# A decoder layer on eight cores: fewer filling and zero products ahead of the first matrix products, and the mean square taken sooner

## The chip, the cores and the metric

The kernel runs on the 8 cores of one Trainium2 chip; cores 0 to 3 are one die, 4 to 7 the other. The metric is the device time of the slowest core in microseconds, median of the runs. TensorE (PE) multiplies matrices, VectorE (DVE) and ScalarE (ACT) work on elements, GpSimd (POOL) does small helpers here, and SyncE (SP) issues nearly all loads.

## The reference, cut to what matters

One layer over 512 tokens of width 1024, in float32: a SwiGLU feed-forward block, a mixer of attentions, and a second feed-forward block, each behind an RMS norm that is modulated by a conditioning vector.

```python
mod = silu(c) @ w_ada + b_ada
sh1, sc1, gt1, sh2, sc2, gt2, sh3, sc3, gt3 = split(mod, 9)
u = rms_norm(h, g_ffn1) * (1 + sc1) + sh1
h = h + 0.5 * gt1 * ((silu(u @ w1_gate) * (u @ w1_up)) @ w1_down)      # D_FF = 2816
u = modulate(h, g_mix, sh2, sc2)
h = h + gt2 * hybrid_mixer(u, ...)
u = modulate(h, g_ffn2, sh3, sc3)
h = h + 0.5 * gt3 * swiglu(u, w2_gate, w2_up, w2_down)
return rms_norm(h, g_final)
```

## The kernel before

Every core computes the first feed-forward block for all 512 tokens, with x kept transposed: eight tiles `hT[:, t]` of 128 features by 512 tokens. Later the core's own 64 tokens go through the mixer's queries and the second block, whose weights stream through 16 slots. Only the opening is touched by the change.

**Split products.** Each operand of the first block is split into a rounded part ("hi") and its residue ("lo"); a product is three: hi x hi, lo weight x hi, hi weight x lo (`split_terms`). ScalarE rounds (`split_hi`), VectorE takes the residue (`split_lo`).

**The opening.** ScalarE squares the eight tiles of x as they land, and VectorE adds them into `sum1`, counted by `s_sum1`. TensorE sums the columns (`bank_ss1`), VectorE turns this into the mean square (`norm_mean`), GpSimd raises it to the power -1/2, and TensorE spreads the result over the partitions (`bank_bc1`). Meanwhile VectorE reduces the columns of `w_ada`, one 128x1024 tile at a time (`ada(i)`, the modulation tiles), which give the shift and the gain of each feature tile (`mod1`). `first_y(t)` multiplies x by gain and root, ScalarE adds the shift and rounds (`u_hi`), `first_low(t)` takes the residue (`u_lo`).

**Filling products.** Where TensorE would wait in the opening it multiplies the identity by itself (`keep_busy`): `WARM[0]` times at first, `WARM_STEPS[n]` times once `s_sum1` has reached n, `WARM[1]` times behind the column sums and `WARM[2]` times behind the broadcast. They write bank 3, which nobody reads before it is started anew.

**The first four feature groups.** Groups are 256 hidden columns wide (two halves s). The first four halves are done slice by slice: for each feature tile kt ("slice kt", kt = 0 to 7) 24 products add to eight banks, ordered by split term j, then half f, then gate or up. Slice kt waits for the rounded weights, for `u_hi`, for the residue of the weights (j = 1) and for `u_lo` (j = 2). For kt < `SOFT` a product with a zero weight and two columns follows each of the 24. The last slice goes bank by bank and lets ScalarE's SiLU start. From group 2 on, `gate_up(g, s)` takes all of a half's slices in turn; it waits for the residue of its weights and for the SiLU that frees its bank, which is the third SiLU of the opening.

**Order on the queues.** SP loads x in four parts, then for each kt two modulation tiles (eight buffers: tile i waits until tile i - 8 is used), slice kt of the weights (five buffers: slice kt waits until TensorE has done slice kt - 5, `s_step`), and for kt = 4 and 5 the halves of group 2. ScalarE works in the order `u_hi(t)`, rounding of slice t + 1, and at the end rounding of slice 7, rounding of group 2's first half, `u_hi(7)`, rounding of its second half. VectorE goes `first_y(t)`, residue of slice t, `first_low(t)`, two modulation tiles, `mod1(t + 1)`; behind the loop stand the two residues of group 2, and only then the product of SiLU and up (`hidden`) that the third SiLU waits for.

Of the kernel before, what the change touches and what calls it, by code (L numbers as in the profile page):

```python
# [33 lines left out]
QT = T // P  # L34
# [38 lines left out]
FIRST_W = FIRST * 2 * P  # L73
SLICES = 5
SOFT = 1
WARM = (12, 5, 6)
WARM_STEPS = {2: 4, 4: 4, 6: 3}
K_TILES = ["kc", "vc", "ks", "kw", "kb"]
KTS = len(K_TILES)
CH = 512  # L80
# [54 lines left out]
def split_terms(hi_a, lo_a, hi_b, lo_b):  # L135
    return ((hi_a, hi_b), (lo_a, hi_b), (hi_a, lo_b))
# [184 lines left out]
def norm_mean(k, total, mean, done):  # L321
    k.nc.vector.tensor_scalar(mean, total, 1.0 / D, RMS_EPS, ALU.mult, ALU.add).then_inc(done, 1)
# [44 lines left out]
def build(nc, a):  # L367
    with ExitStack() as ctx:
        k = allocate(nc, ctx)
# [12 lines left out]
        s_sq1, s_ss1, s_chain1, s_rstd1, s_bc1 = (S(f"n1_{x}") for x in ("sq", "sums", "chain", "rstd", "bc"))  # L382
# [3 lines left out]
        bank_ss1, bank_bc1 = bank[7], bank[6]  # L386
# [72 lines left out]
        def gu_bank(g, s, part):  # L459

            return bank[(4 if g == 1 else 0) + part * 2 + s]
# [28 lines left out]
        with nc.Block() as block:  # L490
# [356 lines left out]
            def _(dve):  # L847
                V = nc.vector

                def ada(i):  # L850

                    tile = ADA_ORDER[i]
                    dve.wait_ge(s_ada_raw[i % ADA_BUFS], 16 * (i // ADA_BUFS + 1))
                    V.scalar_tensor_tensor(ada_weights(i), ada_weights(i), 1.0, k.cbc[:, :], ALU.mult, ALU.mult,  # L854
                                           accum_out=k.mod_raw[:, tile:tile + 1]).then_inc(s_ada_used, 1)
# [60 lines left out]
                for t in range(1, DT):  # L916
                    dve.wait_ge(s_sq1, t + 1)
                    if t > 1:
                        dve.wait_ge(s_sum1, t - 1)
                    V.tensor_tensor(k.sum1[:, :], k.sum1[:, :] if t > 1 else k.sq1[:, 0], k.sq1[:, t % 4], ALU.add)\  # L920
                        .then_inc(s_sum1, 1)
                dve.wait_ge(s_csil, 2)
                ada(0)
                dve.wait_ge(s_ss1, 1)
                norm_mean(k, bank_ss1[:, 0:QT], k.mean[:, :], s_chain1)
                ada(1)
                dve.wait_ge(s_vec, 16)
                V.scalar_tensor_tensor(k.gain[:, 0], k.vec[:, DT:2 * DT], 1.0, k.vec[:, V_G:V_G + DT], ALU.add, ALU.mult)\
# [261 lines left out]
            def _(pe):  # L1190
                M = nc.tensor.matmul

                def gate_up(g, s, kts, parts=(0, 1)):
                    _, hi, lo = gu_parts(g, s)
                    for part in parts:
                        out = gu_bank(g, s, part)[:, :]
                        for kt in kts:
                            for j, (w, x) in enumerate(split_terms(hi[:, part, kt], lo[:, part, kt],
                                                                   k.uh[:, kt], k.ul[:, kt])):
                                mm = M(out, w, x, start=(kt == 0 and j == 0), stop=(kt == DT - 1 and j == 2))  # L1200
                        if kts[-1] == DT - 1:
                            mm.then_inc((s_gate, s_up)[part][s], 1)

                def down(g):
                    _, hi, lo = dn_parts(g)
                    pe.wait_ge(s_dn_lo, g * 2 + 2)
                    for s in range(2):
                        pe.wait_ge(s_hid_lo[s], g + 1)
                    for m in range(DT):
                        if g or m >= 4:  # L1210
                            pe.wait_ge(s_bank, g * DT + m - 3)
                        elif m == 0:
                            pe.wait_ge(s_hid[0], 2)
                            pe.wait_ge(s_hid[1], 2)
                        w = slice(m * P, (m + 1) * P)
                        for s in range(2):
                            x = g % 2 * 2 + s
                            for j, (l, r) in enumerate(split_terms(hi[:, s, w], lo[:, s, w], k.hidh[:, x], k.hidl[:, x])):
                                mm = M(bank[4 + m % 4][:, :], l, r, start=(s == 0 and j == 0), stop=(s == 1 and j == 2))  # L1219
                        mm.then_inc(s_dn_mm, 1)  # L1220

                def down_last(half, m):
                    _, hi, lo = k.dn_last
                    u, cols, w = half * DT + m, tokens_of(half), slice(m * P, (m + 1) * P)
                    if u == 0:
                        pe.wait_ge(s_dn_lo, GLAST * 2 + 2)
                        for s in range(2):
                            pe.wait_ge(s_hid_lo[s], GROUPS)
                    if u < 4:
                        pe.wait_ge(s_bank, GLAST * DT + u - 3)  # L1230
                    elif u >= len(LAST_BANKS):
                        pe.wait_ge(s_bank, GLAST * DT + u - len(LAST_BANKS) + 1)
                    for s in range(2):
                        x = GLAST % 2 * 2 + s
                        for j, (l, r) in enumerate(split_terms(hi[:, s, w], lo[:, s, w], k.hidh[:, x, cols],
                                                               k.hidl[:, x, cols])):
                            mm = M(bank[LAST_BANKS[u % len(LAST_BANKS)]][:, 0:HT], l, r, start=(s == 0 and j == 0),  # L1237
                                   stop=(s == 1 and j == 2))
                    mm.then_inc(s_dn_mm, 1)
# [9 lines left out]
                def keep_busy(n):  # L1249
                    for _ in range(n):  # L1250
                        M(bank[3][:, 0:P], k.idF[:, :], k.idF[:, :], start=True, stop=True)  # L1251
                keep_busy(WARM[0])
                for added, n in WARM_STEPS.items():
                    pe.wait_ge(s_sum1, added)
# [5 lines left out]
                mm.then_inc(s_ss1, 1)  # L1260
                keep_busy(WARM[1])
                pe.wait_ge(s_rstd1, 1)
# [3 lines left out]
                mm.then_inc(s_bc1, 1)  # L1266
                keep_busy(WARM[2])
                pe.wait_ge(s_csil, 2)
                pe.wait_ge(s_ones, 4)
                for kt in range(DT - 1):  # L1270
                    _, hi, lo = (x[:, kt % SLICES] for x in k.first)
                    for j in range(3):
                        if j == 0:
                            pe.wait_ge(s_slice_hi, kt + 1)
                            pe.wait_ge(s_uh1, kt + 1)
                        elif j == 1:
                            pe.wait_ge(s_slice_lo, kt + 1)
                        else:
                            pe.wait_ge(s_ul1, kt + 1)
                        for f in range(FIRST):  # L1280
                            if kt == 0 and j == 0 and f == 2:
                                pe.wait_ge(s_rms1, 1)
                            for part in range(2):
                                w, x = split_terms(hi[:, f, part], lo[:, f, part], k.uh[:, kt], k.ul[:, kt])[j]
                                mm = M(gu_bank(f // 2, f % 2, part)[:, :], w, x, start=(kt == 0 and j == 0), stop=False)  # L1285
                                if kt < SOFT:
                                    mm = M(gu_bank(f // 2, f % 2, part)[:, 0:2], k.zeros[:, :], x[:, 0:2], start=False,
                                           stop=False)
                    mm.then_inc(s_step, 1)
# [378 lines left out]
```

## Time and profile before

| What | us |
|---|---|
| median of 3 runs | 581.86 |
| lowest and highest run | 581.45, 597.1 |
| the profiled execution | 579.86 |
| its span on the slowest core (core 2) | 578.1 |
| spans of cores 0 to 7 | 573.9, 577.5, 578.1, 574.1, 571.9, 576.5, 577.8, 573.4 |
| one modulation tile on VectorE, mean | 1.22 |

The page gives each engine's busy share, the span in 40 slices, the chain of work that ended last, and the costliest groups of instructions. All times are from the start of the core's span. The time of the profiled execution is taken around the span, so it is a little longer. A matmul's duration in the rows is longer than the distance between two starts, since products overlap in the array; rates are read from starts. A row "x8" merges eight instructions that follow each other. One 128x128 float32 filling product leaves two records.

### The profile page before, as it was taken

Reading aid. Unit: us, or ns where it says so; the run is one execution under the profiler, and the core shown is the slowest. Engines: PE = TensorE matmul, PEld = TensorE weight load, DVE = VectorE, ACT = ScalarE, POOL = GpSimd, SP = SyncE. Lnnn points to the kernel's source line nnn. Section 1 sums busy time; section 2 is a strip of 40 time slices with the busy share of each in tenths; the row PEclk is TensorE's granted clock in tenths of the full one; section 3 lists DMA queues with packets and bytes.
Section 4 is the critical chain, followed back from the end, with each engine's and each line's share of the span. In section 5 each row is a group of like instructions: output and inputs, shape, how many; then the busy total and the mean of one; then the engine's idle time right before and its main releaser. Section 6 shows DMA issues by size and latency. Waiting matters only on the chain.

```text
span 578.1 us, 6909 instructions; the slowest of 8 cores (571.9 to 578.1 us)
## 1 busy us (share of the span) xinstructions
PE 554.3 (96%) x2828; PEld 413.3 (72%) x2828; DVE 328.1 (57%) x529; ACT 178.8 (31%) x276; POOL 23.9 (4%) x32
## 2 busy tenths in 40 slices
PE   6999999999999999999999999999999999799995
PEld 4888888887887878788888888899878443333342
DVE  3799894897567575757677668475532730110001
ACT  4322721223112222312221333436513773201011
POOL 0100000000000000000000000053200000100001
PEclk9899999999999999999999999999999999989998
DMA  8999949476665849266363663436199999999991
GB/s 217 340 336 327 317 150 302 176 218 219 185 233 207 285 181 325 112 200 237 111 253 110 254 219 136 155 146 242 50 311 368 322 342 334 339 337 339 341 354 50
DMA packets 28433, 139.90 MB, mean 242 GB/s; under 512 B 4337, under 2 KB 4721, under 8 KB 18418
## 3 DMA queue, kind: packets, MB, share of 16 engines
q1 hardware_dynamic: 28112, 139.34, 70.5%
q8 instruction: 22, 0.36, 0.3%
q10 hardware_dynamic: 290, 0.13, 0.1%
q14 instruction: 9, 0.07, 0.1%
HBM read 139.19 MB, written 0.26 MB: 241 GB/s over the span
## 4 chain that ended last, share of the span: by engine, by line
PE 79%; DMA 8%; DVE 5%; ACT 4%; issue 2%; POOL 1%; POOLq 0%; ACTq 0%; DVEq 0%
PE bank L1200 26%; PE bank L1362 15%; PE bank L1219 14%; PE bank L1285 7%; DMA f_raw_gu<-in_gu 7%; PE bank L1327 5%; PE bank L1355 2%; PE bank L1237 2%; PE bank L1251 2%; DMA identF<-in_ident 1%; ACT f_hi_gu L360 1%; PE bank L1299 1%; PE bank L1467 1%; DVE minus_max L1095 1%; DVE f_hid L903 1%
## 5 line engine op out<-in xcount | busy, mean ns | idle before, releaser
L1200 PE MATMUL bank<-u_hi,f_hi_gu 128*128 128x512 f32 x288 | 112.0, 389 | 0.0
L1200 PE MATMUL bank<-u_hi,f_lo_gu 128*128 128x512 f32 x288 | 112.0, 389 | 0.0
L1200 PE MATMUL bank<-u_lo,f_hi_gu 128*128 128x512 f32 x288 | 112.0, 389 | 0.0
L914 DVE SCALAR_TENSOR_TENSOR hT<-bank,gate,hT 128x512 f32<-128x512 f32 x80 | 57.5, 747 | 24.8 <-PE bank L1219 24.7
L1362 PE MATMUL bank<-stream_slot,u_own 128*64 128x512 f32 (+1 forms) x288 | 63.4, 589 | 1.0 <-DVE u_own L1174 1.0
L1200 PEld LDWEIGHTS bank<-u_hi,f_hi_gu 128*128 128x128 f32 x288 | 54.1, 188 | 11.3
L1200 PEld LDWEIGHTS bank<-u_hi,f_lo_gu 128*128 128x128 f32 x288 | 54.1, 188 | 11.2
L1200 PEld LDWEIGHTS bank<-u_lo,f_hi_gu 128*128 128x128 f32 x288 | 54.1, 188 | 11.2
L1219 PE MATMUL bank<-f_hid_hi,f_hi_dn 128*128 128x512 f32 x144 | 56.6, 393 | 3.5 <-DVE hT L914 3.4
L1219 PE MATMUL bank<-f_hid_hi,f_lo_dn 128*128 128x512 f32 x144 | 56.1, 389 | 0.0
L1219 PE MATMUL bank<-f_hid_lo,f_hi_dn 128*128 128x512 f32 x144 | 56.0, 389 | 0.0
L854 DVE SCALAR_TENSOR_TENSOR ada_extra<-ada_extra,c_broadcast 128x1024 f32<-128x1024 f32 x36 | 42.7, 1220 | 16.7 <-DMA ada_extra<-in_w_ada 16.6
L364 DVE TENSOR_TENSOR f_lo_gu<-f_raw_gu,f_hi_gu 128x2048 fp32r<-128x2048 f32 x18 | 41.1, 2286 | 16.5 <-ACT f_hi_gu L360 16.4
L360 ACT ACTIVATE f_hi_gu<-f_raw_gu 128x2048 fp32r<-128x2048 f32 x18 | 34.5, 1916 | 49.1 <-DMA f_raw_gu<-in_gu 49.0
L854 DVE SCALAR_TENSOR_TENSOR ada_ring<-ada_ring,c_broadcast 128x1024 f32<-128x1024 f32 x36 | 42.6, 1220 | 9.9 <-DMA ada_ring<-in_w_ada 9.9
L1362 PEld LDWEIGHTS bank<-stream_slot,u_own 128*64 128x64 f32 x288 | 20.4, 141 | 37.1 <-issue 34.5
L666 ACT ACTIVATE f_sil<-bank 128x512 f32<-128x512 f32 x22 | 13.1, 597 | 101.1 <-PE bank L1200 99.0
L670 ACT ACTIVATE f_hid_hi<-f_hid 128x512 fp32r<-128x512 f32 x22 | 13.8, 631 | 73.3 <-DVE f_hid L903 60.8
L1219 PEld LDWEIGHTS bank<-f_hid_hi,f_hi_dn 128*128 128x128 f32 x144 | 27.0, 188 | 11.2 <-DVE hT L914 5.6
L1182 DVE TENSOR_TENSOR f_hid<-f_sil,bank 64x512 f32<-64x512 f32 (+1 forms) x6 | 3.9, 645 | 53.1 <-ACT f_sil L838 53.1
L1219 PEld LDWEIGHTS bank<-f_hid_lo,f_hi_dn 128*128 128x128 f32 x144 | 27.0, 188 | 5.7
L1219 PEld LDWEIGHTS bank<-f_hid_hi,f_lo_dn 128*128 128x128 f32 x144 | 27.0, 188 | 5.4
(237 smaller groups left out, 759.7 us busy)
## 6 DMA issues: line engine op xcount, KB each, us to landing
stream_slot<-in_stream SPq DMA_DIRECT2D x57, 1024.0 KB, 12.5
ada_ring<-in_w_ada SPq DMA_DIRECT2D x36, 512.0 KB, 11.5
ada_extra<-in_w_ada SPq DMA_DIRECT2D x36, 512.0 KB, 12.6
f_raw_gu<-in_gu SPq DMA_DIRECT2D x18, 1024.0 KB, 7.1
f_raw_dn<-in_dn SPq DMA_DIRECT2D x18, 512.0 KB, 6.2
f_raw_first<-in_gu_first SPq DMA_DIRECT2D x8, 512.0 KB, 16.6
hT<-in_xT SPq DMA_DIRECT2D x4, 512.0 KB, 8.3
k_w_raw<-in_wk SPq DMA_DIRECT2D x1, 1536.0 KB, 10.5
```

The costliest lines, as they stand in the source:

```text
L360: k.nc.scalar.activation(hi, raw, ACT.Copy).then_inc(done, 1)
L364: builder.tensor_tensor(lo, raw, hi.bitcast(F32), ALU.subtract).then_inc(done, 1)
L666: A.activation(k.sil[:, s], gu_bank(g, s, 0)[:, :], ACT.Silu).then_inc(s_sil[s], 1)
L670: A.activation(k.hidh[:, g % 2 * 2 + s], k.hid[:, s], ACT.Copy).then_inc(s_hid_hi[s], 1)
L854: V.scalar_tensor_tensor(ada_weights(i), ada_weights(i), 1.0, k.cbc[:, :], ALU.mult, ALU.mult, accum_out=k.mod_raw[:, tile:tile + 1]).then ...
L914: V.scalar_tensor_tensor(k.hT[:, m], bank[4 + m % 4][:, :], k.gate[:, 0, m:m + 1], k.hT[:, m], ALU.mult, ALU.add).then_inc(s_bank, 1)
L1200: mm = M(out, w, x, start=(kt == 0 and j == 0), stop=(kt == DT - 1 and j == 2))
L1219: mm = M(bank[4 + m % 4][:, :], l, r, start=(s == 0 and j == 0), stop=(s == 1 and j == 2))
L1237: mm = M(bank[LAST_BANKS[u % len(LAST_BANKS)]][:, 0:HT], l, r, start=(s == 0 and j == 0), stop=(s == 1 and j == 2))
L1285: mm = M(gu_bank(f // 2, f % 2, part)[:, :], w, x, start=(kt == 0 and j == 0), stop=False)
L1327: mm = M(bank[i if i < 2 else i + 2][:, start:start + cols.stop - cols.start], w, x, start=(kt == 0 and j == 0), stop=(kt == DT - 1 and j ...
L1362: mm = M(out[h * OWN:(h + 1) * OWN, 0:n], x, w[:, h * n:(h + 1) * n], start=first, stop=last, skip_group_check=True)
```

## The change

Three edits. `WARM` and `WARM_STEPS` take fewer filling products ahead of the column sums: 12 becomes 2, the second step's 4 becomes 3, the third step's 3 becomes 1. VectorE takes the mean square ahead of modulation tile 0 instead of behind it. In slice 0 the zero products follow only the eight products of the first split term.

```diff
-WARM = (12, 5, 6)
-WARM_STEPS = {2: 4, 4: 4, 6: 3}
+WARM = (2, 5, 6)
+WARM_STEPS = {2: 4, 4: 3, 6: 1}
...
+                dve.wait_ge(s_ss1, 1)
+                norm_mean(k, bank_ss1[:, 0:QT], k.mean[:, :], s_chain1)
                 dve.wait_ge(s_csil, 2)
                 ada(0)
-                dve.wait_ge(s_ss1, 1)
-                norm_mean(k, bank_ss1[:, 0:QT], k.mean[:, :], s_chain1)
                 ada(1)
...
-                                if kt < SOFT:
+                                if kt < SOFT and j == 0:
                                     mm = M(gu_bank(f // 2, f % 2, part)[:, 0:2], k.zeros[:, :], x[:, 0:2], start=False,
                                            stop=False)
```

## Rows read from the trace of the kernel before

**Rows 1.** The page's busy times: engine, busy us, share of span, instructions.

```profile
PE 554.3 (96%) x2828; PEld 413.3 (72%) x2828; DVE 328.1 (57%) x529; ACT 178.8 (31%) x276; POOL 23.9 (4%) x32
```

**Rows 2.** Spans of the cores and their mean granted TensorE clock.

```profile
core 1: 577.5 us, clock 0.987
core 2: 578.1 us, clock 0.986
...
core 6: 577.8 us, clock 0.989
```

**Rows 3.** The chain of waits, core 2: start us, us, what.

```profile
31.59 32.77 PE bank L1285 x144
```

**Rows 4.** Timeline of core 2's opening: start, us, engine, line, operation [idle before].

```profile
9.27 7.08 PE L1251 MATMUL bank<-identF 128*128 128x128 f32 x46 [2.61 <-DMA identF<-in_ident]
12.97 1.49 DVE L920 TENSOR_TENSOR sq_sum<-sq_sum,sq 128x512 f32<-128x512 f32 x2 [0.19 <-ACT sq L643]
16.19 0.95 PE L1258 MATMUL bank<-ones,sq_sum 128*128 128x1 f32 x8
17.18 0.16 DVE L322 TENSOR_SCALAR mean_square<-bank 128x4 f32<-128x4 f32 x1 [1.25 <-PE bank L1258]
18.67 0.21 DVE L862 SCALAR_TENSOR_TENSOR gain<-mod_raw,vec,gain 128x1 f32<-128x1 f32 x1
19.41 1.88 PE L1264 MATMUL bank<-identF,rstd 128*128 128x128 f32 x8 [1.04 <-POOL rstd L329]
23.29 0.48 PE L1285 MATMUL bank<-u_hi,f_hi_first 128*128 128x512 f32 x1
23.63 0.47 PE L1285 MATMUL bank<-u_hi,f_hi_first 128*128 128x512 f32 x1
```

**Rows 5.** Single microseconds of core 2: busy by engine, granted clock, DMA share, GB/s.

```profile
19.00:20.00 1.00, 0.59 (x3) 0.60 (x4) 0.00 (x0) 0.27 (x1) 0.35 (x1) 0.83 1.07 356
22.00:23.00 1.00, 1.00 (x7) 1.00 (x7) 1.00 (x2) 0.82 (x2) 0.00 (x0) 0.50 1.04 397
23.00:24.00 1.00, 1.00 (x9) 0.91 (x8) 1.00 (x3) 0.89 (x2) 0.00 (x0) 0.97 0.99 348
```

**Rows 6.** Timeline of core 2 around slice 7 and group 2.

```profile
58.36 1.06 ACT L360 ACTIVATE f_hi_first<-f_raw_first 128x1024 fp32r<-128x1024 f32 x1 [3.36 <-DMA f_raw_first<-in_gu_first]
61.87 0.75 DVE L879 SCALAR_TENSOR_TENSOR u_lo<-y,mod,u_hi 128x512 fp32r<-128x512 f32 x1 [1.02 <-ACT u_hi L674]
64.20 0.39 PE L1299 MATMUL bank<-u_hi,f_hi_first 128*128 128x512 f32 x1
68.20 0.58 ACT L666 ACTIVATE f_sil<-bank 128x512 f32<-128x512 f32 x1
69.64 0.39 PE L1200 MATMUL bank<-u_hi,f_hi_gu 128*128 128x512 f32 x1
```

**Rows 7.** The same on core 6.

```profile
57.08 0.71 ACT L674 ACTIVATE u_hi<-y,mod 128x512 fp32r<-128x512 f32 x1
64.48 0.75 DVE L879 SCALAR_TENSOR_TENSOR u_lo<-y,mod,u_hi 128x512 fp32r<-128x512 f32 x1 [0.85 <-ACT u_hi L674]
65.38 0.47 PE L1299 MATMUL bank<-u_hi,f_hi_first 128*128 128x512 f32 x1 [0.77 <-DVE u_lo L879]
71.54 0.47 PE L1200 MATMUL bank<-u_hi,f_hi_gu 128*128 128x512 f32 x1 [0.43 <-ACT f_sil L666]
```

**Rows 8.** The same on core 1.

```profile
68.79 0.58 ACT L666 ACTIVATE f_sil<-bank 128x512 f32<-128x512 f32 x1
69.61 0.40 PE L1200 MATMUL bank<-u_hi,f_hi_gu 128*128 128x512 f32 x1
```

**Rows 9.** Core 2: SP's issue of slice 7, and the stretch in which it lands.

```profile
42.64 0.33 SPq L501 DMA_DIRECT2D f_raw_first<-in_gu_first  x1
...
52.00:60.00 8.00, 8.00 (x37) 6.64 (x36) 7.65 (x15) 3.31 (x4) 0.00 (x0) 1.00 0.98 317
```

**Rows 10.** Timeline of core 2: the longest wait between the first block's down products.

```profile
175.50 0.50 PE L1219 MATMUL bank<-f_hid_hi,f_hi_dn 128*128 128x512 f32 x1 [1.36 <-DVE hT L914]
```

## The prediction

> **What bounds the kernel now.** I read the busy shares first: TensorE is busy 96% of the span [rows 1], so a gain has to be a TensorE gain or a shorter wait of TensorE. The spans of the cores come next, since the time is that of the slowest core: cores 2, 6 and 1 stand at 578.1, 577.8 and 577.5 us, and no other is above 576.5 [rows 2]. The profiled execution took 579.86 us, 1.76 above its longest span and 2.00 below the median of the three runs, 581.86; what I work out as a difference I subtract from that median.
>
> The chain of waits shows the opening products as one unbroken block, 144 in 32.77 us or 0.2276 each [rows 3]. In the timeline of core 2 [rows 4] the norm comes before them: the last two additions of squares end at 14.46, the filling products run until about 16.35 (23 of them, two records each, from 9.27), only then come the eight column sums (16.19), the mean on VectorE (17.18), the broadcast of the root (19.41) and the first product (23.29). So the fillers hold the sums back by some 1.7 us, and the first product is late. Yet the question is which wait ends last further on. Slice 7 of the weights is rounded at 58.36, when its load lands; that releases u_lo at 61.87, and by way of two residues of 2048 columns on VectorE the third SiLU, 68.20 to 68.79. TensorE begins slice 7 at 64.20 and group 2 at 69.64 [rows 6]. Slack is thus 1.43 us at the first (64.20 less 62.62, less 0.15 of signalling) and 0.70 at the second (69.64 less 68.79 and 0.15). The 0.15 is core 6's: u_lo ends at 65.23 there, the product starts at 65.38. Core 6 has no slack at all: TensorE waits for u_lo and again for the SiLU [rows 7]. Core 1 has 0.09 (69.61 less 69.37 and 0.15) [rows 8]. So slice 7 and the SiLU ahead of group 2 are a wall that a gain in the opening runs into.
>
> **The parts.** *Zero products.* With one, a pair takes 0.34 us (23.29 to 23.63) [rows 4]; alone a product takes 0.2276 [rows 3]. One zero product is 0.112 us; 8 of 24 stay, 16 go: 1.8 us of TensorE's path in slice 0.
>
> *Filling products.* The diff takes 10 ahead of the first step and 1 and 2 in the steps, 13 of 23. Thirteen at 2 x 0.154 us (7.08 us over 46 records [rows 4]) are 4.0 us, of which only what lies beyond the last addition counts: 16.19 less 14.46 = 1.7. Against it stands the clock: ten fillers with waits between them may leave the array at its lower level. The eight records of the sums take 0.95 us, so 1.9 at half the clock, and the mean comes at 15.5 to 16.5, 0.7 to 1.7 us earlier; the low clock at the broadcast and the last six fillers is what core 2 already has (0.50) [rows 5].
>
> *The mean ahead of the first modulation tile.* VectorE now waits for the sums with both tiles behind it. From the mean to the end of the gain are 1.70 us now (17.18 to 18.88) with one tile in it; a second one of 1.22 makes 2.9. The broadcast ends 4.1 us after the mean (21.29), at full clock half of its 1.88 sooner, 3.2: the tiles hide under it, cost 0. If that cover went, each late microsecond would delay the first product by one. Freeing buffer 0 one to two us later delays the loads of tiles 8 and 9, slice 4 and the next group queued behind them on SP. The DMA engines are busy through it (share 1.07 at 19) [rows 5] with a long queue, so that costs 0; were it to run dry, the landing of slice 7 would be late by as much, and the wall with it. GpSimd's queue holds only the power, and it moves with the mean.
>
> *Sum at the first product and behind.* It starts 0.7 to 1.7 us earlier, 21.6 to 22.6 on core 2. Then 8 x 0.34 + 16 x 0.2276 + 144 x 0.2276 = 39.1 us bring TensorE to slice 7 at 60.7 to 61.7, instead of 64.20. There it meets the landing of slice 7: it was issued at 42.64 and landed 15.7 us later, in a stretch where the DMA engines are busy 98% [rows 9]. Every load ahead of it in the queue is the same and in the same order, so an earlier issue shortens only the time in the queue. Slice 7 starts at 62.77, ends at 68.2, and group 2 starts at 68.94: of the 2.5 to 3.5 us taken away, 0.7 are left on core 2, 0.1 on core 1 and 0 on core 6. Later loads are released by steps of TensorE (load_gu and load_dn wait for them), so what is left is carried to the end. Spans: 577.4, 577.4 and 577.8, the longest 0.3 below before. Prediction: **581.86 - 0.3, taken as 581.5 us**. Its own range, with 0 and 0.7 as ends and the 0.4 by which the two lower runs differ, is 580.8 to 582.3.
>
> This sum does not ask where the first product lands: with only the zero products' 1.8 us TensorE reaches slice 7 at 62.4, still ahead of 62.77.
>
> **The clock as a rule.** On core 2 the clock goes to 1.2 GHz in microsecond 19 and is back at 2.4 in 23 (shares 0.83 and 0.97) [rows 5], after column sums, ten filler records and 1.04 us of waiting. The Trainium skill (TensorE: Matmul & The Clock Gate, The HAM clock gate) says that the half clock is the default and that sustained activity releases it, so that fewer fillers would leave more of the opening slow. By that rule the products of the first microsecond or two would take about twice as long, 0.5 us lost per slow microsecond; the wall would absorb two slow ones.
>
> **Rivals.** *The clock falls in the new waits* (0.26). TensorE now waits about 1.1 to 2.1 us before slice 7 and 0.75 before group 2. Core 6 is worst: its u_hi of slice 6 ends at 57.79, slice 6 takes 24 x 0.2276 = 5.5 to 63.3, and u_lo frees slice 7 at 65.38 [rows 7]. For it: a wait of 1.04 us with thin work before it was followed by the fall above. Against it: 1.36 us at 174 between dense products passed without one [rows 10]. Price: a low stretch like that of rows 5, 19.66 to 23.06 by the shares, is 3.4 us and costs half of it, 1.7. In slice 7 of core 6 the 0.75 behind it gives part back: +0.95; if it falls behind the second wait, the whole 1.7. It decides as soon as more than 1.5 us of slice 7 run low. Time: 582.8 to 583.6, slower than before. The skill's same section warns of idle gaps between bursts of products; no stall of 2 us stands in the rows to test it.
>
> *The landing moves with its issue* (0.14). SP issues slices 5, 6 and 7 when TensorE ends slices 0, 1 and 2, so up to 3 us earlier now. For it: issue and landing could be tied by turns among queued loads; against it, the saturated stretch [rows 9], and core 6, whose u_lo starts 2.6 us after core 2's (64.48 and 61.87) while its TensorE was ready for slice 7 at 64.61, only 0.4 after core 2's [rows 6, 7]. Some 3.1 us then arrive: 578.8.
>
> *The start trips the current limit* (0.05). Bare products follow at once behind eight padded ones, on eight cores together. Price from the runs: the highest of the three is 597.1, +15.2. Against it: 1.00 is granted in all dense stretches before. The Trainium skill (TensorE: Matmul & The Clock Gate, the peak-current limiter) has a die fall to 13/16 of the clock under dense products on three cores; this trace does not agree, as the three slowest of eight busy cores grant 0.986 to 0.989 on average [rows 2]. By that rule both kernels would be slow alike.
>
> *The opening does not change* (in the forecast's chance): if the sums have to wait for squares that land later, 1.8 us remain, and the wall takes them as above.
>
> The forecast has 0.55. **Range 578.8 to 583.6**: from the rival in which everything arrives to the clock's whole price. About 2% (11.6 us) is what a measurement here tells from no change. Faster by that would take four times all that is removed: 0.01. Slower by it only through the current limit: 0.04. Within: 0.95.
>
> **What would show it.** Eight zero products instead of 24; the mean before the first modulation tile, at 15.5 to 16.5; first product near 22; slice 1 about 6.4 us after it (31.45 - 23.29 = 8.16 before); TensorE waiting over 1 us for u_lo at slice 7 and 0.7 for SiLU at group 2; slice 7 rounded within 1 us of 58.4 on core 2. Wrong would be: rounding of slice 7 some 3 us earlier (the second rival), a granted share of 0.5 anywhere between 57 and 75 us (the first), or group 2 beginning after 69.6 at full clock with the DMA engines not busy, which no case holds.

## The result, and the profile after

The changed kernel takes 579.28 us (median of 7 runs, 577.98 to 580.31); the kernel before, run again beside it, 581.45. The ratio is 0.9968 with an interval of 0.9954 to 0.9983: 1.9 us less, between 1.0 and 2.7. The ratio leaves out the one run of the kernel before that took 597.1 us, 2.9% above its fastest. The forecast was 581.5, in a range of 578.8 to 583.6. The time lies in the range and within 2%, but outside the likeliest case's own 580.8 to 582.3.

The page of the profiled execution (580.01 us) and its spans, the slowest core first:

```profile
PE 554.2 (96%) x2786; PEld 411.0 (71%) x2786; DVE 327.7 (57%) x529; ACT 179.0 (31%) x276; POOL 23.9 (4%) x32
```

```profile
core 4: 578.2 us, clock 0.988
...
core 2: 577.1 us, clock 0.986
...
core 1: 576.2 us, clock 0.985
```

TensorE has 42 instructions fewer: 26 records of 13 filling products, and 16 zero products. These rows answer to [rows 1, 2]. Now core 2's opening after the change, timeline, beside [rows 4]:

```profile
9.70 4.34 PE L1251 MATMUL bank<-identF 128*128 128x128 f32 x18 [3.67 <-DMA identF<-in_ident]
14.99 1.07 PE L1258 MATMUL bank<-ones,sq_sum 128*128 128x1 f32 x8
16.10 0.16 DVE L322 TENSOR_SCALAR mean_square<-bank 128x4 f32<-128x4 f32 x1 [1.16 <-PE bank L1258]
18.76 0.21 DVE L862 SCALAR_TENSOR_TENSOR gain<-mod_raw,vec,gain 128x1 f32<-128x1 f32 x1
18.35 1.98 PE L1264 MATMUL bank<-identF,rstd 128*128 128x128 f32 x8 [1.06 <-POOL rstd L329]
22.23 0.47 PE L1285 MATMUL bank<-u_hi,f_hi_first 128*128 128x512 f32 x1
```

The sums start at 14.99 instead of 16.19 and the mean at 16.10 instead of 17.18. The gain is ready at 18.97 and the broadcast ends at 20.33, so both modulation tiles are hidden under it. The first product moved by 1.06 us. Further on in the same timeline, beside [rows 6]:

```profile
59.62 1.06 ACT L360 ACTIVATE f_hi_first<-f_raw_first 128x1024 fp32r<-128x1024 f32 x1 [3.45 <-DMA f_raw_first<-in_gu_first]
63.13 0.75 DVE L879 SCALAR_TENSOR_TENSOR u_lo<-y,mod,u_hi 128x512 fp32r<-128x512 f32 x1 [1.18 <-ACT u_hi L674]
64.03 0.47 PE L1299 MATMUL bank<-u_hi,f_hi_first 128*128 128x512 f32 x1 [2.00 <-DVE u_lo L879]
70.18 0.47 PE L1200 MATMUL bank<-u_hi,f_hi_gu 128*128 128x512 f32 x1 [0.43 <-ACT f_sil L666]
```

The wait is there: 2.00 us for u_lo, the product 0.15 behind its end (63.88), and again a wait for the third SiLU. The slowest core, core 4, shows the same in its chain of waits (start, us, what), where before no transfer of a slice stood [rows 3]:

```profile
25.83 14.63 PE bank L1285 x64
40.48 17.96 DMA f_raw_first<-in_gu_first
69.02 22.02 PE bank L1200 x96
```

The chain runs from TensorE's release of slice 7's load (40.48) through 17.96 us of loading to group 2; the products between no longer set the time. Slice 7 is rounded at 58.46 there, and at 58.36 on core 2 before. Means over the eight cores, in us, each the plain average of one event's start per core:

| | first product | slice 7 issued | slice 7 rounded | slice 7's products | group 2 | span |
|---|---|---|---|---|---|---|
| before | 22.94 | 42.34 | 58.05 | 64.02 | 69.55 | 575.4 |
| changed | 22.54 | 40.07 | 57.59 | 62.38 | 68.30 | 574.5 |

The issue moved by 2.3 us, the rounding by 0.5 and group 2 by 1.25. The 0.5 can't be told from chance: in the nine profiles of the other runs that leave the loads alone or only issue them later, the same average is anything from 57.4 to 59.2. Six cores now wait for the SiLU and four for u_lo; before, core 6 alone waited for either.

### The profile page after: what moved, and what is told of

It is laid out like the page before. It is cut to its first block, busy times and chain, and to the rows that moved or that the text cites. A ratio compares the mean times of both kernels' runs of the same rounds, so it can differ in the third digit from the quotient of the medians.

```text
span 578.2 us, 6825 instructions; the slowest of 8 cores (571.2 to 578.2 us)
## 1 busy us (share of the span) xinstructions
PE 554.2 (96%) x2786; PEld 411.0 (71%) x2786; DVE 327.7 (57%) x529; ACT 179.0 (31%) x276; POOL 23.9 (4%) x32
## 4 chain that ended last, share of the span: by engine, by line
PE 66%; DMA 18%; DVE 6%; ACT 5%; issue 3%; POOL 0%; SPq 0%; POOLq 0%; DVEq 0%; ACTq 0%
PE bank L1200 25%; PE bank L1219 13%; PE bank L1362 11%; DMA f_raw_gu<-in_gu 8%; DMA stream_slot<-in_stream 5%; PE bank L1327 5%; DMA f_raw_first<-in_gu_first 3%; PE bank L1285 3%; PE bank L1355 2%; PE bank L1237 2%; ACT f_hi_gu L360 2%; DMA hT<-in_xT 2%; PE bank L1467 1%; PE bank L1251 1%; DVE f_hid L903 1%
## 5 line engine op out<-in xcount | busy, mean ns | idle before, releaser
L914 DVE SCALAR_TENSOR_TENSOR hT<-bank,gate,hT 128x512 f32<-128x512 f32 x80 | 57.1, 746 | 22.4 <-PE bank L1219 22.4
```

The source lines that it names most:

```text
L914: V.scalar_tensor_tensor(k.hT[:, m], bank[4 + m % 4][:, :], k.gate[:, 0, m:m + 1], k.hT[:, m], ALU.mult, ALU.add).then_inc(s_bank, 1)
```

## The experiments

The theory is a wall, a time before which TensorE can't go on, however early it comes: slice 7 lands when the full load queue lets it, u_lo hangs on it, and VectorE's two residues and the third SiLU hang on it too. The rivals are that TensorE alone bounds the opening, that the landing moves with its issue, and that the clock decides.

The runs labelled a1 to a4 and c1 to c4 came on two chips that granted TensorE 0.81 of its clock from soon after the first product on, in every profile; in all other runs there the cores' mean grant is 0.82 to 0.89. TensorE then reaches slice 7 between 1.0 and 6.8 us after u_lo would have let it start, so these runs test the parts before the wall and the loads, not the wall. The b runs came on a chip that grants the full clock in most runs.

**a4: issue slice 5, 6 and 7 later.**

```diff
-sp.wait_ge(s_step, kt - SLICES + 1)
+sp.wait_ge(s_step, kt - SLICES + 2)
```

> The changed kernel with slices 5, 6 and 7 issued one slice of TensorE later (5.4 us). Bandwidth theory: they land as before, since they only stood in a full queue; rounding of slice 7 within 1 us of 57.6 on average, group 2 unchanged. Rival, the landing moves with the issue: rounding of slice 7 and group 2 up to 5.4 us later, time up by as much (0.9%).

Core 2, SP's issue and ScalarE's rounding:

```profile
47.44 0.33 SPq L501 DMA_DIRECT2D f_raw_first<-in_gu_first  x1
...
56.96 1.06 ACT L360 ACTIVATE f_hi_first<-f_raw_first 128x1024 fp32r<-128x1024 f32 x1 [2.80 <-DMA f_raw_first<-in_gu_first]
```

Beside it the fillers-only kernel (a2) on the same chip and core, issued at 42.27:

```profile
56.86 1.06 ACT L360 ACTIVATE f_hi_first<-f_raw_first 128x1024 fp32r<-128x1024 f32 x1 [3.00 <-DMA f_raw_first<-in_gu_first]
```

Issued 5.2 us later, it is rounded 0.1 later. Over eight cores a4 issues at 47.50 and rounds at 57.62; a3, on the same chip, does so at 39.92 and 57.52, and the changed kernel at 40.07 and 57.59. The rival in which the landing moves with its issue falls. Group 2 could not test it, since TensorE was late there. The ratio to before is 0.9989 (0.9961 to 1.0017).

**b1: one megabyte taken from ahead of slice 7.** The changed kernel with the load of group 2's second half behind slice 7.

```diff
-                    if kt in (4, 5):
-                        load_gu(2, kt - 4)
+                    if kt in (4, 7):
+                        load_gu(2, kt // 7)
```

> The changed kernel with the load of group 2's second half (1 MB) moved behind slice 7 on SP's queue. Bandwidth theory: 1 MB at 330 GB/s is 3.2 us, so slices 6 and 7 and their modulation tiles land 3.2 us earlier; TensorE's wait ahead of slice 7 goes (it begins near 61.5 on average, when TensorE is ready), and the wait for the third SiLU shrinks; group 2 begins 0.7 to 1.5 us earlier than in the changed kernel, time 0.7 to 1.5 us lower (0.1 to 0.25%) than the changed kernel's. Rival, the landing does not hang on what stands ahead in the queue: nothing moves, or the second half of group 2 comes late and costs.

Core 2:

```profile
55.39 1.07 ACT L360 ACTIVATE f_hi_first<-f_raw_first 128x1024 fp32r<-128x1024 f32 x1 [2.27 <-DMA f_raw_first<-in_gu_first]
...
61.31 0.39 PE L1299 MATMUL bank<-u_hi,f_hi_first 128*128 128x512 f32 x1
66.75 0.39 PE L1200 MATMUL bank<-u_hi,f_hi_gu 128*128 128x512 f32 x1
```

Neither product has a wait any more, on any core, and none appears before group 2's second half, whose load now lands later. Slice 7 is rounded at 54.34 on average, 3.25 earlier than in the changed kernel (3.2 expected), slice 7's products stand 39.1 us behind the first product, and group 2 at 66.56. From the first product to group 2 it is 44.53 us instead of 45.76: the wall was worth 1.23. The ratio to before is 0.9959 (0.9944 to 0.9973), with a median of 577.59.

**b2: the SiLU's wait alone.** The changed kernel with VectorE's `gu_lo(2, 1)` moved from ahead of `hidden(0, 0)` to behind `hidden_lo(1, 1)`.

> The changed kernel with VectorE's residue of group 2's second half moved behind the products of SiLU and up of the first groups. Wall theory with two walls in a row: slice 7 still begins when u_lo is there, but the wait for the third SiLU (0.3 to 0.46 us on six cores) goes; group 2 0.3 to 0.7 us earlier, time 0.3 to 0.6 us lower than the changed kernel's. Rival: the moved residue is late for the second half of group 2, which then waits.

Core 7, its first product of slice 7 and of group 2:

```profile
63.55 0.47 PE L1299 MATMUL bank<-u_hi,f_hi_first 128*128 128x512 f32 x1 [1.36 <-DVE u_lo L879]
...
69.08 0.39 PE L1200 MATMUL bank<-u_hi,f_hi_gu 128*128 128x512 f32 x1
```

The second wait is gone on all cores, the first stays on seven. Slice 7 to group 2 takes 5.52 us on average against 5.92: 0.40 won, as expected. The moved residue costs no wait before the second half. The ratio is 0.9978 (0.9961 to 0.9994), by which it can't be told from the changed kernel.

**b3: both edits, and b4: both edits and no zero product** (`SOFT = 0`).

> Both edits of the two runs before it. Wall theory: neither slice 7 nor group 2 waits; group 2 begins 39.1 + 5.5 us behind the first product, near 67.1 on average, 1.2 us earlier than in the changed kernel, time 1.2 us lower than the changed kernel's and about 0.5% below the kernel before.

> The same with no zero product at all. Wall theory: with the walls gone the eight zero products (0.9 us) are on TensorE's path again, so group 2 begins 0.9 us earlier than with both edits alone, where it moved nothing in the changed kernel. If VectorE's own chain is next (5.2 us a slice against TensorE's 5.44), less. Rival, the walls were not what held the changed kernel: the same small step with and without them.

b3, core 3:

```profile
62.72 0.39 PE L1299 MATMUL bank<-u_hi,f_hi_first 128*128 128x512 f32 x1
...
68.16 0.39 PE L1200 MATMUL bank<-u_hi,f_hi_gu 128*128 128x512 f32 x1
```

b3 goes from the first product to group 2 in 44.53 us on average, just b1's figure: with slice 7 there early, the SiLU was no wall. The ratio is 0.9961 (0.9944 to 0.9978).

In seven of the eight runs of b4 a pair of cores or a whole die shows a mean grant of 0.90 to 0.96 instead of 0.98 or more; the median is 596.54 us and there is no ratio. A lower grant of this kind shows in 5 of 19 runs of the kernel before, 0 of 7 of b1, 4 of 13 of b2 and 2 of 7 of b3. In the profile of b4 it is cores 2 and 3; the other six take 43.84 us from the first product to group 2, 0.69 less than b3. Two of them just touch u_lo (waits of 0.30 and 0.36 us), and the four without a wait take 43.63, the whole 0.9 of eight zero products less. So these are on TensorE's path again once the wall is gone.

A finer measure than the slowest core is the mean span of the cores, taken over the dies at the full clock in all runs of one session (in brackets its standard error, the uncertainty of a mean by its scatter): before 575.13 (0.10), b2 573.76 (0.18), b1 573.07 (0.19), b3 572.83 (0.18), b4 571.58 (0.25). So the load's edit beats the SiLU's by 0.7, both together can't be told from the load's alone, and b4's undisturbed dies gain 1.25 beyond b3. The changed kernel did not run in that session; in its own it had 574.24 (0.13), but the kernel before was 1.3 us slower there by the slowest core (581.1 and 579.8, means at the full clock), so the two sessions can't be compared more finely than that. That b1 beats the changed kernel is shown by the opening alone, one profile of eight cores each (44.53 and 45.76); their two ratios, 0.9959 and 0.9968, overlap. Of the versions that hold the clock b1 has the lowest median, and it beats the kernel before.

**The parts, one by one.** On the two chips at 0.81, with the changed kernel beside them.

> The kernel before with only the zero products behind the second and third split term taken out. Wall theory (TensorE reaches slice 7 earlier and then waits for u_lo of slice 7 and the third SiLU, which hang on the landing of slice 7): first product unchanged (mean over the cores 22.9 us), slice 1 begins 6.4 instead of 8.16 us behind it, group 2 begins on average 0.8 us earlier than before (69.55), and the time falls by 0.8 us (0.14%). Rival, TensorE alone bounds the opening: group 2 and the time 1.8 us earlier (0.31%).

> The kernel before with only the 13 filling products taken out. Wall theory: mean square 0.5 to 0.8 us earlier, since the sums now run at half the clock; the broadcast 0.3 to 0.5 and the first product 0.4 earlier on average, group 2 about 0.3 earlier, time 0.3 us lower (0.05%), which no run can tell from nothing. Rival, the fillers were the whole late start: first product 1.7 earlier and time 1.7 us lower (0.29%). Rival, the clock stays low into the products: first product earlier, but slice 1 up to 1.7 us later.

> The kernel before with only the zero products of the second and third term taken out, again. Provided the clock is at 2.4 GHz behind the opening, the wall theory expects slice 7 no earlier than 0.15 us behind u_lo on the cores that wait, group 2 on average 0.8 us earlier than in the kernel before (69.55), and 0.8 us less per core at the end. Rival, TensorE alone bounds: 1.8 us.

> The kernel before with only the 13 filling products taken out, again. Provided the clock is at 2.4 GHz behind the opening: first product 0.4 to 1.0 us earlier (22.94 on average in the kernel before), group 2 0.3 to 0.5 earlier, end 0.3 to 0.5. Rival, the fillers' whole 1.7 us reach the first product.

> The changed kernel with the mean square behind modulation tile 0 again, as in the kernel before. Tile 0 is reduced by about 15.9 and the sums end near 16.3 on average, so the mean is held back by 0 to 0.3 us on most cores and by up to 1 where tile 0 lands late; behind slice 7 the wall hides it: group 2 and the end as in the changed kernel, within 0.2. Rival, the order of the mean carries a part of the change: first product, group 2 and end 0.5 us or more later.

> The changed kernel itself, for comparison on the same chip. Group 2 near 68.3 on average, TensorE waiting for u_lo and for the third SiLU on about half of the cores or more; ratio to the kernel before 0.995 to 0.998, and 1.1 to 1.3 us less per core.

> The changed kernel with no zero product at all. Wall theory: TensorE reaches slice 7 another 0.9 us earlier, waits that much longer there, and group 2 begins where it does now (68.3 on average, at most 0.2 earlier through the cores that had slack); time as the changed kernel. Rival, TensorE bounds: 0.9 us less (0.15%). Rival, the bare start trips the clock: a granted share under 1 behind the first products and a longer time.

| means, us | mean square | broadcast ends | first product | first product to slice 7 |
|---|---|---|---|---|
| old fillers (before, a1, c1) | 17.31 | 20.91 | 22.74 | |
| fillers only (a2, c2) | 16.08 | 19.81 | 21.63 | 45.3 |
| changed, old mean order (c3) | 16.59 | 20.34 | 22.14 | 43.9 |
| zero products only (a1, c1) | 17.37 | 20.84 | 22.64 | 44.0 |
| changed (c4; a4 with late issue) | 16.24 | 20.24 | 22.07 | 44.1 |
| none (a3) | 15.91 | 19.81 | 21.69 | 43.2 |

The ratios on the first chip are 0.9984 (0.9954 to 1.0014) for a1, 0.9987 (0.9964 to 1.0009) for a2 and 0.998 (0.9959 to 1.0) for a3: none is clear of no change. On the second the dies differ in clock in every run of every kernel, so only the mean over all cores and runs compares: before 629.8, c1 1.4 less, c2 1.1, c3 1.9 and c4 1.9 less, each known to 0.3 to 0.5. So fillers and zero products both count there and the order of the mean (c3 against c4) nothing that can be seen; their sum, 2.5, is not told from 1.9. The 0.8 and 0.3 expected of the two parts at full clock, and that a3 moves group 2 by at most 0.2 there, stay untested. a3 against a4 puts group 2 0.81 us earlier behind the first product (49.54 and 50.35): where TensorE is too late to meet the wall, the eight zero products count.

## Why the prediction was right or wrong, point by point

**Zero products.** Eight instead of 24, and from the first product to slice 1 6.45 us on core 4 (6.4 forecast, 8.16 before). Right.

**Filling products.** The mean at 16.10 on core 2 is within 15.5 to 16.5. The first product gained 1.06 there, within 0.7 to 1.7, but on average of the cores only 0.40. Over the eight profiles with few fillers and the new order it is at 22.05, over the three with the old number at 22.74: 0.7, the low end. In the two profiles compared, the sums start 1.34 us earlier on average, the mean 0.73, and the broadcast ends 0.31 earlier. The slower pace took the rest: on five of eight cores the sums take 1.86 or 1.87 us where [rows 4] have 0.95, as "1.9 at half the clock" had it, and from the mean to the end of the broadcast it is 3.6 us in the three profiles and 4.0 in the eight. Core 4, and one microsecond of it:

```profile
14.97 1.87 PE L1258 MATMUL bank<-ones,sq_sum 128*128 128x1 f32 x8
16.70 2.48 PE L1251 MATMUL bank<-identF 128*128 128x128 f32 x10
```

```profile
15.00:16.00 1.00, 1.00 (x5) 1.00 (x6) 0.00 (x0) 0.00 (x0) 0.00 (x0) 1.00 1.08 279
```

The granted clock in this row is 1.00, so that the core was still at its lower level of 1.2 GHz is read from the doubled duration and not from the clock. The Trainium skill (TensorE: Matmul & The Clock Gate, The HAM clock gate) has the array at half clock until sustained activity; the 1.87 us behind interrupted fillers agree, the granted share does not show it.

**The mean's order.** It cost nothing, as forecast, and won nothing that can be seen either (c3).

**The wall.** Right in place and mechanism: both waits appeared, with 0.15 of signalling, and a4 and b1 show what it hangs on. From the start of slice 7 to that of group 2 it is 6.15 us on core 2 (64.03 to 70.18) instead of 5.44, so the second wait is 0.7, as forecast; the row's 0.43 is less because it counts from the modelled end of the product before. The mark "within 1 us of 58.4 on core 2" missed by 0.2: 59.62. A landing on one core scatters by a few us between executions (56.86 in a2, on the same core).

**The sum for the slowest core failed.** The step was "Spans: 577.4, 577.4 and 577.8, the longest 0.3 below before". It took the slack of the three slowest cores of one execution and gave core 6 nothing. But which core lands late changes: core 6 rounded slice 7 at 60.98 before and 57.61 after, and core 4, the fastest before, is the slowest after. Behind group 2 the cores spread by more than the opening can move them: span less start of group 2 is 503.9 to 508.5 before and 504.0 to 509.2 after. So the slowest core need not be the one with the late landing, and the average gain is the one to take: 1.25 us at group 2, 0.9 in the mean spans of the two profiles.

The same trace gives nearly that. Where the landing holds it, the third SiLU starts 9.84 us behind the rounding of slice 7 (68.20 less 58.36 on core 2), so with its 0.58 and the 0.15 group 2 can't begin sooner than 10.57 us behind that rounding. On the eight cores before, this leaves a slack of 1.7, 0.1, 0.7, 2.6, 0.9, 1.4, 0 and 0.1 us, 0.9 on average. The ratio says 1.9, between 1.0 and 2.7: the 1.25 lies in it, the 0.9 just below it, and whether the rest is real stays open.

**Rivals.** *The clock falls in the new waits*: no, 1.00 is granted on all eight cores from 57 to 80 us. Core 2's 2.00 us wait lies in these three-microsecond stretches (granted clock third from the right):

```profile
60.00:63.00 3.00, 2.03 (x9) 1.33 (x8) 1.93 (x2) 3.00 (x3) 0.00 (x0) 1.00 1.00 333
63.00:66.00 3.00, 1.97 (x9) 1.66 (x10) 2.87 (x3) 2.50 (x3) 0.00 (x0) 1.00 1.01 347
```

*The landing moves with its issue*: no (a4). *The start trips the current limit*: not in the seven runs of the changed kernel on the chip of the result, but in b4, which goes further the same way. The forecast put 0.05 on it and said that its trace does not agree with the rule of the Trainium skill (TensorE: Matmul & The Clock Gate, the peak-current limiter); the profiles on two other chips do.

## What to carry to other kernels

A gain ahead of a transfer that is bound by bandwidth is worth only the slack up to its landing; that slack should be read on all cores and averaged, since the slowest core of one execution is made of many stages. What moves such a landing is the bytes ahead of it in the queue, not its own issue: putting 1 MB behind it won another 1.2 us up to group 2, as much as the whole change had won there. Zero products that cost 0.11 us each can also keep the granted clock up for longer, so their removal has to be tried in many runs and on several chips.

## What the runs showed of the hardware

**A limit of the clock at 0.81, by chip and by density.** On two of the chips every core fell to it within some microseconds of the first product. With 24 zero products between the first ones (c2, core 2; first product 22.4) and with eight (c4, core 2; 20.9), microseconds around the fall (granted clock third from the right):

```profile
34.00:35.00 1.00, 1.00 (x6) 0.84 (x5) 1.00 (x3) 0.62 (x1) 0.00 (x0) 1.00 0.89 315
35.00:36.00 1.00, 1.00 (x5) 0.83 (x4) 0.96 (x4) 0.00 (x0) 0.00 (x0) 0.87 1.06 360
```

```profile
28.00:29.00 1.00, 1.00 (x6) 0.81 (x6) 1.00 (x3) 0.17 (x1) 0.00 (x0) 1.00 1.00 348
29.00:30.00 1.00, 1.00 (x6) 0.84 (x5) 0.93 (x5) 0.89 (x1) 0.00 (x0) 0.89 1.08 352
```

On average it comes 12.8 us behind the first product with 24 (a2, c2), 8.0 with eight (a1, a4, c1, c3, c4, whatever the fillers) and 6.7 with none (a3). So 16 zero products buy 4.8 us at full clock, 1.8 of them their own. The other 3.0 us of work would take 0.5 more at 0.81, where slice 7 takes 6.30 us instead of 5.44, which is why the path to slice 7 differs by 1.3 and not 1.8 in the table. The price of the state is large: 633 and 641 us for the kernel that takes 580 elsewhere. Each of the two chips was used in one session, so chip and session can't be told apart.

b4 shows it on a chip that mostly holds 1.00, and on two cores of a die: microsecond 27 on core 2, 4 to 5 us behind its first product, and on core 0 of the same die:

```profile
27.00:28.00 1.00, 1.00 (x6) 0.83 (x5) 1.00 (x2) 1.00 (x2) 0.00 (x0) 0.87 1.04 344
...
27.00:28.00 1.00, 1.00 (x6) 0.82 (x5) 1.00 (x2) 0.00 (x0) 0.00 (x0) 1.00 1.08 406
```

The Trainium skill (TensorE: Matmul & The Clock Gate, the peak-current limiter) has the whole die at 13/16 once three of its cores are dense. The two chips agree, 0.81 on all cores; the profiles of the forecast, the result and b1 do not, which grant 1.00 to eight dense cores, nor does b4, where cores 0 and 1 keep 1.00 beside cores 2 and 3 at 0.81. Here the measurement decides.

**Waits and the clock gate.** A wait of 2.00 us between dense products left the clock at 2.4 GHz (1.00 granted), where 1.04 us behind column sums of one column and a few fillers preceded a fall [rows 5].
